# Sparse prompt attention from the last query tile to the first, with the first cached pages in other buffers

### What does this kernel compute?

```
score = einsum('bqhk,bqh->bqk', relu(s), wi)            # per query, all keys
_, idx = lax.top_k(where(admissible, score, -inf), topk)
logits = einsum('bqgrd,bqkgd->bqgrk', qg, kg) * HEAD_DIM ** -0.5
p = softmax(where(valid, logits, -inf), axis=-1)
o = einsum('bqgrk,bqkgd->bqgrd', p, vg)
y_c = o * silu(dg)
```

### What does the change do?

The jobs are listed from tile 15 down to tile 0. With them the quarters turn round: SP loads, and stores, tokens 1536 to 2047 first and tokens 0 to 511 last. The spare buffer for transposed weights is handed over at job 30 in place of 41, and lies in `lg[0]`. In the sample attention's buffers four of the five of `da_b` come first, then `sb_a`, then the fifth, so that the first stick-breaking pages lie over the masks of tiles 7 to 15 alone. `load_first_pages` takes the kind of page as an argument: the 16 stick-breaking pages are loaded after the second quarter, the 16 sparse pages after the third. Each call reads the page numbers for itself. Since `da_b` now lies under the first four blocks of `wo`, these are loaded later than the rest.

```diff
-        pT_early, pT_late = (arena[:, a:a + 1024].rearrange("p (g k) -> p g k", g=2) for a in (ARENA - 1024, 12288))
+        pT_early = arena[:, ARENA - 1024:ARENA].rearrange("p (g k) -> p g k", g=2)
+        pT_late = lg[0][:, :, 2 * FREE:3 * FREE]
...
-        DJOBS = [(t, c) for t in range(NT) for c in range(3)]
+        DJOBS = [(t, c) for t in range(NT - 1, -1, -1) for c in range(3)]
...
-        JLATE = 41
+        JLATE = 30
...
-            toks = slice(q * FREE, (q + 1) * FREE)
+            toks = slice((3 - q) * FREE, (4 - q) * FREE)
...
                 if q + 2 < 4:
                     sp.wait_ge(s_dz, at(s_dz, l * NDU + DFIRST[12 * (q + 1)]))
                     load_sparse_queries(sp, l, q + 2)
+                if q == 1:
+                    sp.wait_ge(s_db, at(s_db, 2 * (l * NDU + DFIRST[27])))
+                    sp.wait_ge(s_dav, at(s_dav, l * NDU + DFIRST[JLATE]))
+                    load_first_pages(sp, l, load_stick_page)
                 if q == 2:
                     sp.wait_ge(s_dz, at(s_dz, l * NDU + DFIRST[36]))
-                    sp.wait_ge(s_db, at(s_db, 2 * (l * NDU + DFIRST[42])))
                     sp.wait_ge(s_dys[0], at(s_dys[0], 32 * (l + 1)))
                     sp.wait_ge(s_az0, at(s_az0, l + 1))
                     load_queries(sp, l)
-                    load_first_pages(sp, l)
-                    sp.wait_ge(s_dav, at(s_dav, l * NDU + DFIRST[JLATE]))
+                    load_first_pages(sp, l, load_sparse_page)
                     load_new_rows(sp, l)
...
+        da_b = [carve(APC * 256) for _ in range(4)]
         sb_a = [carve(APC * 768) for _ in range(4)]
-        da_b = [carve(APC * 256) for _ in range(5)]
+        da_b = [carve(APC * 256)] + da_b
...
-        def load_first_pages(sp, l):
+        def load_first_pages(sp, l, load):
             for q in range(4):
                 for jj in range(APC):
-                    pg = page(sp, q, jj)
-                    load_stick_page(sp, l, q, jj, pg)
-                    load_sparse_page(sp, l, q, jj, pg)
+                    load(sp, l, q, jj, page(sp, q, jj))
...
             sp.wait_ge(s_aav, at(s_aav, V0 + chunk_unit(24) + ACH + 1))
             load_output_first(sp, l)
+            sp.wait_ge(s_aav, at(s_aav, V0 + chunk_unit(28) + ACH + 1))
+            sp.dma_start(wo[:, 0:4, :], w_out[l].rearrange("(c p) n -> p c n", p=P)[:, 0:4, :]).then_inc(s_ow[0], 16)
...
-            sp.dma_start(wo[:, 0:5, :], src[:, 0:5, :]).then_inc(s_ow[0], 16)
+            sp.dma_start(wo[:, 4:5, :], src[:, 4:5, :]).then_inc(s_ow[0], 16)
```

More of the change, by code:

```diff
@@ L1332, in build @@
         DL = 3
-        JLATE = 41
-        assert 12288 >= SC_OFF[13] and 12288 + 1024 <= SC_OFF[14]
+        JLATE = 30
+        assert (DJOBS[JLATE - 4][0] + 1) * P <= 2 * FREE
         def weightsT(i):
@@ L1384, in sparse_sync @@
                 sp.wait_ge(s_dy, at(s_dy, l * NDJ + 12 * (q + 1)))
-                sp.dma_start(YTD[640:1024, q * FREE:(q + 1) * FREE].rearrange("(c p) t -> p c t", p=P), dyo[q % 2]).then_inc(s_dys[q % 2], 16)
+                sp.dma_start(YTD[640:1024, (3 - q) * FREE:(4 - q) * FREE].rearrange("(c p) t -> p c t", p=P), dyo[q % 2]).then_inc(s_dys[q % 2], 16)
                 if q + 2 < 4:
@@ L1407, in logits @@
                 w = width(t, x)
-                q = t // 4
+                q = 3 - t // 4
                 if e % 12 == 0 and x == 0:
@@ L1529, in build @@
         NAV = NAU + ACH
+        da_b = [carve(APC * 256) for _ in range(4)]
         sb_a = [carve(APC * 768) for _ in range(4)]
-        da_b = [carve(APC * 256) for _ in range(5)]
+        da_b = [carve(APC * 256)] + da_b
+        assert 4 * APC * 256 >= SC_OFF[7]
         alg_1 = carve(NKEY)
@@ L2006, in output_tensor @@
                 if t == 0:
-                    pe.wait_ge(s_ow[0], at(s_ow[0], 48 * (l + 1)))
+                    pe.wait_ge(s_ow[0], at(s_ow[0], 64 * (l + 1)))
                 if t < NT:
```

### What does the profiler show before the change?

How to read it: one execution, slowest core, us unless ns; L and a number is a source line. 1 busy time by engine, 2 the same in 40 slices (tenths; PEclk the granted TensorE clock), 3 DMA queues, 4 the chain that set the end, 5 groups by cost and what they waited for, 6 DMA issues and landing times. The chain is left out here.

```text
span 4872.1 us, 71199 instructions
## 1 busy us (share of the span) xinstructions
PE 4540.9 (93%) x25390; PEld 2608.6 (54%) x25390; DVE 3541.8 (73%) x5925; ACT 1625.3 (33%) x2410; POOL 1345.9 (28%) x1329
## 2 busy tenths in 40 slices
PE   8988999999699998899989889999996999988999
PEld 6423445744376666564464234457444666665643
DVE  2786999999889653554527869999998896535545
ACT  3552101100366665330035521011003666653300
POOL 3310146200111797110033101462001117971100
PEclk9999999999899999999999999999998999999999
DMA  2102111211311002885211021112113110028842
GB/s 77 33 16 71 49 23 37 76 57 62 111 53 55 23 27 81 268 271 171 97 46 32 16 71 49 22 40 75 59 61 109 55 53 23 27 87 272 271 136 91
DMA packets 343730, 396.44 MB, mean 81 GB/s; under 512 B 100311, under 2 KB 264242, under 8 KB 340050
## 3 DMA queue, kind: packets, MB, share of 16 engines
q1 hardware_dynamic: 318034, 375.10, 24.7%
q10 hardware_dynamic: 25344, 16.79, 1.3%
HBM read 297.71 MB, written 94.14 MB: 80 GB/s over the span
## 5 line engine op out<-in xcount | busy, mean ns | idle before, releaser
L976 DVE TENSOR_SCALAR_CACHE_REDUCE arena<-arena 128x384 uint8<-128x384 f32 (+14 forms) x960 | 1405.2, 1534 | 6.9 <-DVE arena L1014 0.5
L850 PE MATMUL banks<-arena 128*128 128x512 f32 x2176 | 937.4, 592 | 0.0
L850 PEld LDWEIGHTS banks<-arena 128*128 128x128 f32 x2176 | 409.9, 189 | 520.4 <-issue 520.4
L853 PE MATMUL banks<-arena 128*128 128x384 f32 (+1 forms) x2048 | 620.3, 459 | 2.9 <-POOLq L144 2.9
L1488 POOL TENSOR_SCALAR arena<-arena 128x128 f32<-128x128 f32 (+15 forms) x192 | 578.3, 3026 | 59.9 <-DVE arena L1514 57.2
L1289 DVE TENSOR_TENSOR_SCAN arena<-arena 128x129 f32<-128x129 f32 (+3 forms) x480 | 508.0, 1109 | 72.3 <-ACT arena L1209 58.5
L853 PEld LDWEIGHTS banks<-arena 128*128 128x128 f32 x2048 | 379.9, 189 | 208.4 <-issue 4.2
L450 DVE SCALAR_TENSOR_TENSOR arena<-arena 128x512 f32<-128x512 f32 (+3 forms) x532 | 403.5, 758 | 118.3 <-ACT arena L418 69.2
L2013 PE MATMUL banks<-arena 128*128 128x512 f32 x1024 | 445.0, 597 | 13.3 <-DMA arena<-in_w_out 13.3
L1503 DVE CUSTOM_DVE_ANT_0 arena<-banks,arena 128x512 f32<-128x512 f32 (+3 forms) x480 | 269.6, 607 | 237.0 <-PE banks L1414 236.8
L357 PE MATMUL banks<-arena 64*128 64x512 f32 (+3 forms) x1216 | 308.4, 594 | 60.9 <-ACT arena L418 59.6
(11 more groups left out here) (200 smaller groups left out, 5558.9 us busy)
## 6 DMA issues: line engine op xcount, KB each, us to landing
arena<-in_cache_sb_kv SPq DMA_DIRECT2D x256, 384.0 KB, 4.3
arena<-in_cache_dsa_kv SPq DMA_DIRECT2D x144, 128.0 KB, 4.3
arena<-in_x_prompt SPq DMA_DIRECT2D x32, 512.0 KB, 4.1
arena<-mixT SPq DMA_DIRECT2D x32, 512.0 KB, 4.0
arena<-xs SPq DMA_DIRECT2D x32, 512.0 KB, 4.4
arena<-in_cache_dsa_kv ACTq DMA_DIRECT2D x112, 128.0 KB, 4.5
arena<-in_w_in SPq DMA_DIRECT2D x8, 1536.0 KB, 7.6
out<-arena SPq DMA_DIRECT2D x64, 192.0 KB, 1.9
```

The costliest lines, as they stand in the source:

```text
L850: m = nc.tensor.matmul(bank[i % 4][:, :], W2[c % 2][:, k, j * P:(j + 1) * P], xT[:, k, t * FREE:(t + 1) * FREE], start=(k == 0), stop=(k = ...
L853: m = nc.tensor.matmul(bank[i % 4][:, 0:WD[name]], xT[:, k, t * P:(t + 1) * P], W2[c % 2][:, k, 0:WD[name]], start=(k == 0), stop=(k == KC ...
L976: nc.vector.tensor_scalar(out[0:r, 0:v.shape[-1]], v, thr[0:r, t:t + 1], 0.0, ALU.is_ge, ALU.add, accum_out=cnt[0:r, t:t + 1]).then_inc(s_ ...
```

### How fast was the old version?

| | us |
|---|---|
| median of three runs | 4870.93 |
| their lowest and highest | 4870.72, 4872.74 |
| the profiled execution, time | 4873.81 |
| the profiled execution, span from the first to the last instruction | 4872.1 |
| PE busy | 4540.9 (93%) |
| DVE busy | 3541.8 (73%) |
| ACT busy | 1625.3 (33%) |
| POOL busy | 1345.9 (28%) |

### Faster or slower?

About level: a run takes 0.41% more time than it did.

The changed kernel takes 4888.45 us (median of 7 runs, 4882.70 to 4892.79), the kernel before 4870.72 beside it (7 runs, 4866.68 to 4872.74). The medians are 17.7 us apart. The ratio is 1.0041, with a 95% interval of 1.0032 to 1.0051, so the change costs 16 to 25 us. The forecast was 4887, 16 us more than before. The profiled execution has a span of 4885.5 us against 4872.1.

The account below looks back on a forecast made before the run. The prediction took TensorE to bound the kernel nearly everywhere, with gaps at the sparse stage's ends and SP's late last store bounding its end after the change. 4870.9 + 2 x (6.8 + 1.3) = 4887 us, range 4866 to 4901.

Parts of the forecast that it names:

- SP's queue: Sparse stage's end: 28.1 us of SP work behind the third store makes the last store 9.3 us late, 6.8 per layer.
- The order alone: Sparse stage with SP left out: the reversed job order reaches the next stage 2.5 us earlier per layer.
- The start: Sparse stage's wide start: first transposes at 25.7 us, TensorE idle some 6 us before, then 2.6 us for half clock.
- my sign of 24 to 27: Sparse stage's start: first transposes 24 to 27 us after the first logits would show the forecast right.
- Output weights: Before the output stage: 2 MB issued late take 5.1 us and land 1.3 us later per layer, behind the residual tile.
- the bound of 0 for engines that never run dry: Output weights: lower bound, no added time per layer if the DMA engines never run dry; upper bound +5.
- The sum: Whole kernel, two layers: 2 x (6.8 + 1.3) = 16 us slower, giving 4887 us.
- the 0 that I gave: Forecast's lower bound per layer, in 0 to +13: 4.5 less if the clock holds, 2 less if job 35's gate is early.
- The tail hides SP: Rival, sparse stage's end: SP is not late, so -2.5 + 1.3 per layer, 4868.5 us; chance 0.15.
- Weights the larger loss: Rival, output weights: SP late and the 2 MB at 210 GB/s, 23.6 us slower, 4894.5 us; chance 0.1.
- Nothing happens: Rival, sparse stage: ends change places and SP's lateness equals the order's gain, about 2.5 us; 4871 to 4874 us; chance 0.13.
- Faster: Rival, sparse stage's start: TensorE holds 2.4 GHz and SP is hidden, 5.7 us gained per layer, 4859.5 us; chance 0.07.

Follow-up runs that it names:

- both edits: Changed kernel with each page number read once and kept, and the samples' queries and rows loaded behind the stick-breaking pages; 4865.45 us, ratio to the kernel before 0.9993.
- late_weights: Kernel before the change, with only the first four row blocks of the output weights issued as late as in the changed kernel; 4872.56 us, ratio 1.0003.
- kept numbers: Changed kernel with each first page's number kept in a register from the stick-breaking load for the sparse load; 4869.73 us, ratio to the kernel before 1.0003.
- the order from tile 12: Kernel with both edits, first quarter's tiles in the order 12 to 15, then 11 down to 0; 4863.35 us, ratio to the kernel before 0.9987.
- the order from tile 8: Kernel with both edits, tiles in the order 8 to 11, 12 to 15, then 7 down to 0; 4856.13 us, ratio to the kernel before 0.9972.

### Why was the prediction right, step by step?

**SP's queue, right and shown.** Third store at +313.94 (forecast 313.7), 28.21 us from there to the last store (28.2), last store at +342.15 (341.9), next stage at +346.38 (345.6). SP is 9.28 us late (9.3). Taking SP's work away brought the time back, more of it lengthened the stage by as much. In layer 0 SP is 10.63 us late: the third store took 5.15 us to land, and the tail was 18.17. In layer 1 SP goes on 4.37 us after that store's issue (4.6 in the sum), and the median landing of all eight stores is still the 4.4 of the earlier trace rows. The estimate of 3.8 us by the Trainium skill, DMA: Bandwidth & Descriptors, section Anatomy of one DMA — SWDGE (gpsimd) path, which is for the other kind of queue, would have been short by 0.6 here; the last stores of the stage, of the same size, landed in 3.46 us with both edits.

**The order alone, right in sign, a little small.** The forecast was -2.5 us per layer with SP hidden; both edits measure -3.6 and -3.1 in the stage, from one profiled execution each.

**The start, two errors that cancel.** In layer 1 the first transposes come at +23.28, not 25.7, and so miss my sign of 24 to 27: the granted clock was 1.00 in the first 8 us, where I had taken over the 0.50 of the earlier trace rows. The trace of the kernel before already held a warning, for in its layer 0 the clock was 0.63 over those 8 us. PE's idle time ahead of them is the 6.00 us of the forecast, and half clock follows it:

```profile
4066.00:4072.00 6.00, 0.58 (x4) 0.00 (x0) 2.31 (x10) 2.10 (x2) 6.00 (x2) 0.72 0.00 0
4072.00:4078.00 6.00, 5.42 (x16) 2.75 (x16) 1.31 (x4) 3.01 (x3) 6.00 (x3) 0.50 0.00 0
4079.00:4090.00 11.00, 10.84 (x100) 7.53 (x99) 4.76 (x20) 7.37 (x7) 9.99 (x3) 1.00 0.01 2
```

The way from there to the logits of jobs 40 and 41 took 4354.75 - 4072.58 = 282.2 us, where the sum had 274.8 + 2.6 + 1.5 = 278.9. So the terms from the first transposes on were 3.3 us too small together, the start 2.4 too large, and job 40's logits came at +305.45 against 304.6. PE idled 2.56 us on this way, where I had kept 1.5 for waits; the rest of the 3.3 is work and clock. That the two errors nearly cancel is luck. The tail from there to the last gate, 27.4 us, was forecast as 27.7.

**Output weights, size not told, reason wrong.** The forecast was +1.3 per layer. The means of the issue-to-product times differ by 1.2, which the spread of the two layers before does not confirm, and the whole kernel does not tell it from 0. The 2 MB did not take 5.1 us: 11.1 us passed from their issue at 4633.26 to the product at 4644.40. The transfers issued ahead of them were not over by then: the last of the other weights, issued at 4624.74, landed 12.19 us later. The stretches show it:

```profile
4626.00:4630.00 4.00, 4.00 (x67) 3.22 (x66) 0.95 (x3) 0.00 (x0) 0.00 (x0) 1.00 1.05 276
4630.00:4633.00 3.00, 2.65 (x25) 2.10 (x23) 1.16 (x4) 0.00 (x0) 0.00 (x0) 1.00 1.04 213
4633.00:4636.00 3.00, 3.00 (x29) 2.55 (x27) 0.72 (x2) 0.00 (x0) 0.00 (x0) 1.00 1.04 209
4636.00:4640.00 4.00, 0.88 (x9) 0.62 (x6) 0.34 (x1) 0.00 (x0) 0.00 (x0) 1.00 1.01 382
4640.00:4645.00 5.00, 0.60 (x1) 0.50 (x2) 0.00 (x0) 0.00 (x0) 0.00 (x0) 0.71 1.07 364
```

The DMA engines (next to last column, their busy share) never ran dry between 4626 and the product, as they had not before. The loads to 64 partitions at a time, at about 210 GB/s, only moved ahead of the rest. So the bound of 0 for engines that never run dry was nearer in kind. Whether anything was added on top, such as the residual tile, these runs do not show.

**The sum.** 2 x 6.8 = 13.6 us were forecast for the sparse stages, 16.0 measured. In layer 1 (+7.6) 0.5 of the missing 0.8 us is the way from the last store to the next stage, 4.23 us against the 3.7 of the sum. In layer 0 (+8.4) the first transposes come 1.0 later than in layer 1 (granted clock 0.81 over the first 8 us), and the third store takes 0.8 longer to land. Stages of the same program differ by as much: those of late_weights, 340.91 and 339.52, are 1.2 and 0.7 longer than before's. The total of 16 against 17.7 is inside the interval (15.6 to 24.8). One bound does not follow from its own terms: 4.5 and 2 off 8.1 leave 1.6 us per layer, not the 0 that I gave.

**The rivals.** "The tail hides SP" would have been right if SP had 9 us less to do: that is the kernel with kept numbers, whose ratio of 1.0003 has the 0.9995 worked out for this rival inside its interval. "Weights the larger loss" is excluded by late_weights. "Nothing happens" needed an SP that is late by no more than the order gains; the order gained about 3 us per layer, and SP was 9.28 and 10.63 late. "Faster" needed a full clock from the start, which layer 1 had, through the idle time, after which the clock was 0.50, and an SP that is done in time, which it was not.

### What carries over to other kernels?

Before work is handed to a queue "later, when its buffer is free", lay out the time between the two things that the queue must wait for, and count everything that it issues in between: here 28.2 us of one store's landing and plain issuing met a tail of 18.9, and no engine's busy share showed it. A loop that is split in two pays its per-item overhead twice; in layer 0, where SP is the last one with and without them, the second sixteen register reads made up 8.6 of the 10.6 us by which it is late. When work of unequal sizes runs in a pipeline, the first item should be small enough to fill it quickly as well as the last; turning the order round gained about 3 us per stage here, since it made the end narrow and the start wide, and a middle-sized start with a narrow end gained another 5.7.

### What did the runs show of the hardware?

At the start of the sparse stage the granted clock differs between executions and even between the layers of one. The first eight products took 1.99 us in layer 1 of the changed kernel and 3.40 in layer 0, behind the same 2.97 to 2.99 us of idle time, and the first transposes followed at +23.28 and +24.25. The ten stages of the five kernels that begin with tile 15 fall into three groups: with a granted clock of 1.00 over the first 8 us the first transposes came at +23.3 (six stages), with 0.81 to 0.84 at +24.2 to +24.3 (three), with 0.60 at +25.2 (one). The forecast's 25.7, priced at 0.50, is in line with them. Behind 6.00 us of idling half clock came in each of the profiles that begin with tile 15 (eight transposes in 1.97 us), and behind the 3.61 us of the order from tile 12 as well (1.97); behind 1.51 us, in the order from tile 8, it did not (1.09 and, in layer 0, 1.10).

The sample attention, whose program is the same in all kernels but for the late weights and the places of its buffers, took between 248.3 and 254.6 us in eighteen layers of nine profiles, in no order by kernel. With a spread of 6.3 us, one profile cannot settle differences of a few microseconds per layer there, and the stage's 1.7 and 2.2 us in the first table are no effect that these runs show. Why it varies was not tried.
